# Window attention with keys and queries kept by channel, the even heads' scores of a block ahead of the odd heads'

**Profile.** The page is one execution under the profiler, slowest core; times in us unless marked ns, Lnnn a source line. Parts: engine busy times, 40 slices in busy tenths (PEclk is TensorE's granted clock), DMA queues, the critical chain, the costliest instruction groups (busy, mean ns, idle before and its releaser), DMA issues. The chain is left out here.

```text
span 1458.8 us, 45193 instructions; the slowest of 8 cores (1432.5 to 1458.8 us)
## 1 busy us (share of the span) xinstructions
PE 1241.5 (85%) x20313; PEld 1049.5 (72%) x20313; DVE 620.3 (43%) x1369; ACT 489.0 (34%) x1016; POOL 301.1 (21%) x299
## 2 busy tenths in 40 slices
PE   2789889999999999999999979985667547897497
PEld 2679878888988888888988947765555435677265
DVE  3654455445435435435433123108753344432353
ACT  3643434343333333333332133215210032332342
POOL 0243134303223213213211001005422010011200
PEclk9899999999999999999999989996655555755699
DMA  7501110110320220220211435200000284610131
GB/s 177 185 31 60 50 42 32 60 47 16 74 62 16 73 65 15 73 65 16 72 56 34 131 89 172 91 4 5 4 6 3 80 225 127 203 49 19 51 130 58
DMA packets 69246, 100.89 MB, mean 69 GB/s; under 512 B 11239, under 2 KB 49909, under 8 KB 68918
## 3 DMA queue, kind: packets, MB, share of 16 engines
q1 hardware_dynamic: 65568, 92.61, 21.8%
q0 software_dynamic: 2176, 5.03, 0.9%
q10 hardware_dynamic: 1310, 0.37, 0.1%
HBM read 83.58 MB, written 15.49 MB: 68 GB/s over the span
## 5 line engine op out<-in xcount | busy, mean ns | idle before, releaser
L1486 PE MATMUL p_pj<-p_w_high,p_x_high 128*128 128x264 f32 (+4 forms) x704 | 241.8, 344 | 1.4 <-DVE p_w_low L1882 1.4
L1486 PE MATMUL p_pj<-p_w_high,p_x_low 128*128 128x264 f32 (+4 forms) x704 | 221.2, 314 | 0.3 <-issue 0.3
L1486 PE MATMUL p_pj<-p_w_low,p_x_high 128*128 128x264 f32 (+4 forms) x704 | 221.3, 314 | 0.0
L1486 PE MATMUL p_pj<-p_x_high,p_w_high 128*128 128x256 f32 x512 | 153.7, 300 | 28.2 <-DVE p_w_low L1882 27.8
L1486 PE MATMUL p_pj<-p_x_high,p_w_low 128*128 128x256 f32 x512 | 145.4, 284 | 0.0
L1486 PE MATMUL p_pj<-p_x_low,p_w_high 128*128 128x256 f32 x512 | 145.2, 284 | 0.0
L1486 PEld LDWEIGHTS p_pj<-p_w_high,p_x_high 128*128 128x128 f32 (+1 forms) x704 | 132.0, 187 | 16.0 <-issue 1.2
L1486 PEld LDWEIGHTS p_pj<-p_w_high,p_x_low 128*128 128x128 f32 (+1 forms) x704 | 132.3, 188 | 10.1
L1486 PEld LDWEIGHTS p_pj<-p_w_low,p_x_high 128*128 128x128 f32 (+1 forms) x704 | 132.3, 188 | 7.9
L1486 PEld LDWEIGHTS p_pj<-p_x_high,p_w_high 128*128 128x128 f32 x512 | 98.0, 191 | 30.8 <-issue 28.0
L1486 PEld LDWEIGHTS p_pj<-p_x_low,p_w_high 128*128 128x128 f32 x512 | 98.4, 192 | 0.4
(11 more groups left out here) (580 smaller groups left out, 2553.9 us busy)
## 6 DMA issues: line engine op xcount, KB each, us to landing
p_x_raw<-in_x_fm SPq DMA_DIRECT2D x32, 512.0 KB, 5.3
p_x_rows<-in_x_rows SPq DMA_DIRECT2D x16, 1024.0 KB
work<-in_w_in SPq DMA_DIRECT2D x8, 1024.0 KB, 12.2
work<-in_w_in SPq DMA_DIRECT2D x12, 512.0 KB, 6.9
c_prev<-att_rows SPq DMA_DIRECT2D x24, 256.0 KB, 11.5
att_rows<-p_rows SPq DMA_DIRECT2D x20, 256.0 KB, 2.3
wo<-in_w_out SPq DMA_DIRECT2D x4, 1024.0 KB
c_own<-att_rows SPq DMA_DIRECT2D x8, 384.0 KB, 7.3
```

The costliest lines, as they stand in the source:

```text
L1486: last = mm(out, lhs[a], rhs[b], start=start and n == 0, stop=stop and n == 2)
```

**Timings so far.**

- time, median of 3 runs: 1468.81 us (1463.17 to 1534.15)
- profiled execution, its time and its span: 1460.55 us, 1458.8 us
- spans of the eight cores: 1432.5 to 1458.8 us
- busy, share of the span: PE, PEld, DVE, ACT, POOL: 85%, 72%, 43%, 34%, 21%
- mean granted TensorE clock, slowest core: 0.869
- window attention, first to last TensorE instruction: 1220 to 1339 us
- DMA, whole span: 100.89 MB, 69 GB/s

**Task.**

```python
A_PATTERNS = ((128, 1), (512, 4), (2048, 16))
def _dilated_band(q, k, v, slopes, dil, steps):
    # rows reordered into residue classes mod dil; blocks of 128 queries
    sc = jnp.einsum('znqhd,znkhd->znhqk', qb, kb)        # 4 heads of 64 channels
    sc = sc - slopes[:, None, None] * (dist * dil).astype(F32)
    sc = jnp.where(valid[None, :, None], sc, NEG_MASK)
    m = sc.max(-1)
    p = jnp.exp(sc - m[..., None])
    den = p.sum(-1)
    num = jnp.einsum('znhqk,znkhd->znqhd', p, vb)
# also returned: k_rows, v_rows (token by token) of the last 2048 positions
```

**Patch.** Keys are projected by channel (AK: channels x 256 tokens, two halves), values by token (AV), and queries of the own rows by channel, already scaled by 1/8. All keys (128 partitions x 2 x 2560) and queries lie in SBUF before the blocks begin; scores read them with a stride of the dilation. Blocks fetch values only. The own keys are transposed back once for the output, in two steps of four transposes. Dilation 16 uses one score product of 160 columns for each class (128 earlier keys, 32 own) and one value product of 32 rows for each class's own values. The score banks double, the score buffers are three, the ring is five, and the loads for the next stage are cut in pieces, one behind each fetch. The bias tables of dilation 16 change to match.

```diff
 # prefix: projection and taking
-                                "F1": (W_F, F_W, n), "I": (W_I, BW, n % KD), "A0": (W_ATT, 2 * BW, n),
-                                "A1": (W_ATT, 2 * BW, n)}[g]
+                                "F1": (W_F, F_W, n), "I": (W_I, BW, n % KD), "AK": (W_ATT, P, n % KD),
+                                "AV": (W_ATT + BW, BW, n % KD)}[g]
...
+                if g == "AK":                                            # VectorE
+                    done(tt(rows[:, 0, :].rearrange("p (a t) -> p a t", a=2),
+                            bank_of[g, s][:, :].rearrange("p (a t) -> p a t", a=2),
+                            rstd_row[:, s % 2:s % 2 + 1, :].broadcast_to([P, 2, TOKENS]), M), "keys_in")
...
 # own projection: gates by token, queries by channel
+                        elif groups[g][0] == "att" and tile is not None:
+                            lhs, rhs = h_parts[a][:, k, columns_of(tile)], w[b][:, k, BW:]
+                            out = pj[n % RING][:, 0:BW]
...
+                    nc.vector.scalar_tensor_tensor(queries[:, QUERIES.index(tile), :], pj[n % RING][:, :], D ** -0.5,
+                                                   rstd_row[:, :, :].rearrange("p s t -> p (s t)"), ALU.mult, ALU.mult)\
...
 # window attention: loads
-        self.own = sb("own", [P, ATT_RING, 3 * BW])
-        self.prev = sb("prev", [P, ATT_RING, GROUP_16, 2 * BW])
+        self.kT, self.qT = sb("kT", [P, 2, SPAN + OWN]), sb("qT", [P, 2, OWN])
+        self.own, self.prev = (sb(n, [P, ATT_RING, GROUP_16, BW]) for n in ("own", "prev"))
...
+            for b in blocks[RING:]:
+                ago(sp, "o_done", b, RING)
+                rows.fetch(sp, b)
+                if b.t - RING < 5:
+                    ahead(sp, b.t - RING)
...
 # window attention: TensorE
             def score(b):
-                x, per = b.t % 2, P // b.prevs
-                need(pe, "own_ready", b)
-                need(pe, "prev_ready", b)
+                x, width = b.t % 2, spans(b)[1]
+                if b.dil == 16:
+                    pe.wait_ge(far_in, 16 * rows.n_far)
+                ago(pe, "biased", b, 2)
                 for odd in range(2):
-                    if b.t:
-                        need(pe, "biased", blocks[b.t - 1], odd + 1)
                     for pair in range(2):
                         d, at = slice(odd * D, (odd + 1) * D), pair * 2 * P
-                        for c in range(b.prevs):
-                            qs = slice(c * per, (c + 1) * per)
-                            nc.tensor.matmul(s_ps[odd][qs, at:at + P], qT[d, x, pair, qs],
-                                             prev_kT[d, x, pair, c * P:(c + 1) * P], start=True, stop=True)
-                        last = nc.tensor.matmul(s_ps[odd][:, at + P:at + 2 * P], qT[d, x, pair, :],
-                                                own_kT[d, x, pair, :], start=True, stop=True)
-                    done(last, "s_done")
+                        for qs, q0, k0, n in b.groups():
+                            last = mm(s_ps[x][odd][qs, at:at + width],
+                                      qT[d, pair, q0:q0 + (n - 1) * b.dil + 1:b.dil],
+                                      kT[d, pair, k0:k0 + (width - 1) * b.dil + 1:b.dil], start=True, stop=True)
+                        if pair:
+                            done(last, "s_done")
...
             def weigh(b):
...
                 for h in range(H):
-                    out, v = o_ps[:, h * D:(h + 1) * D], slice(BW + h * D, BW + (h + 1) * D)
-                    for c in range(b.prevs):
-                        qs = slice(c * per, (c + 1) * per)
-                        nc.tensor.matmul(out[qs, :], PT[:, x, 2 * h, qs], prev[:, slot, c, v],
-                                         start=True, stop=False)
-                    last = nc.tensor.matmul(out, PT[:, x, 2 * h + 1, :],
-                                            own[:, slot, 2 * BW + h * D:2 * BW + (h + 1) * D],
-                                            start=False, stop=True)
+                    cols = slice(h * D, (h + 1) * D)
+                    for c, (qs, _, _, _) in enumerate(b.groups()):
+                        mm(o_ps[qs, cols], PT[:, x, 2 * h, qs], prev[:, slot, c, cols], start=True, stop=False)
+                        last = mm(o_ps[qs, cols], PT[0:width, x, 2 * h + 1, qs], own[0:width, slot, c, cols],
+                                  start=False, stop=True)
                 done(last, "o_done")
-            run((turn, score, turn_back, weigh))
+            run(((0, score), (1, keys_back), (2, turn_back), (3, weigh)))
```

More of the change, by code:

```diff
@@ L1133, in prefix_order @@
         for g in groups:
-            n = KD * (1 if g[0] in "FAE" else 2)
-            units += [(g, k, 2.0 if g[0] == "A" else 1.0) for k in range(n)]
+            n = KD * (1 if g[0] in "FE" else 2)
+            units += [(g, k, 1.0) for k in range(n)]
     total, spent, order, later = sum(u[2] for u in units), 0.0, [], {}
@@ L1449, in _ @@
                         fetch_channels(s + 1, half)
[L1450 to L1454, removed]
+                if name == "take AK":
+                    need(sp, "keys_in", s - KV_FROM)
+                    sp.dma_start(channels(io["att_rows"], (s - KV_FROM) * TOKENS, BW),
+                                 rows[:, 0, :].rearrange("p (a n) -> p a n", a=2)).then_inc(att_out[0], 16)
+                elif name == "take AV":
+                    need(sp, "values_in", s - KV_FROM)
+                    at = (s - KV_FROM) * TOKENS
+                    sp.dma_start(io["att_rows"][at:at + TOKENS, 2 * BW:3 * BW].rearrange("(t p) n -> p t n", p=P),
+                                 rows[:, 1, :].rearrange("p (t n) -> p t n", t=TILES)).then_inc(att_out[1], 16)
                 elif name.startswith("take") and s == SAMPLE_STEP:
@@ L1748, in take @@
                                 scale=rstd[:, s % 2, t:t + 1]), "vC_ready")
-                elif g[0] == "A":
-                    t = int(g[1])
-                    need(act, "att_ps", s - KV_FROM, t + 1)
+                elif g == "AV":
+                    need(act, "att_ps", s - KV_FROM)
                     if s > KV_FROM:
-                        act.wait_ge(att_out[t], 16 * (s - KV_FROM))
-                    done(do(rows[:, t, :], bank_of[g, s][:, :], ACT.Copy, scale=rstd[:, s % 2, t:t + 1]),
-                         "att_rows")
+                        act.wait_ge(att_out[1], 16 * (s - KV_FROM))
+                    for t in range(TILES):
+                        cols = slice(t * BW, (t + 1) * BW)
+                        done(do(rows[:, 1, cols], bank_of[g, s][:, cols], ACT.Copy, scale=rstd[:, s % 2, t:t + 1]),
+                             "values_in")
                 elif g[0] == "E":
@@ L2192, in project_own @@
         extra = sb("extra", [EXTRA, len(OWN_GROUPS) * OWN_GROUP])
-        att = [sb(f"att{n}", [P, 512]) for n in range(2)]
+        att, queries = [sb(f"att{n}", [P, BW]) for n in range(2)], sb("queries", [P, 2, OWN])
         last_rows = sb("last_rows", [CONV - 1, 3 * BW])
@@ L2198, in project_own @@
         groups = OWN_GROUPS
+        QUERIES = (-1, -2)
         units = [(g, n) for g, (kind, _) in enumerate(groups)
-                 for n in (range(OWN_GROUP // P) if kind == "fm" else range(1, NT + 1))]
+                 for n in (range(OWN_GROUP // P) if kind == "fm" else
+                           (*range(1, NT + 1), *QUERIES) if kind == "att" else range(1, NT + 1))]
         units = [u for g in range(len(groups)) for u in [v for v in units if v[0] == g] + [(g, None)]]
@@ L2234, in by_dve @@
         def by_dve(n):
-            return groups[units[n][0]][0] == "fm" and units[n][1] is not None
+            kind, tile = groups[units[n][0]][0], units[n][1]
+            return tile is not None and (kind == "fm" or tile in QUERIES)
         def wait_taken(eng, n):
@@ L2324, in _ @@
             pe.wait_ge(act_taken, sum(not by_dve(n) for n in range(len(units))))
-            pe.wait_ge(dve_taken, OWN_GROUP // P)
+            pe.wait_ge(dve_taken, sum(by_dve(n) for n in range(len(units))))
             pe.wait_ge(early, 48)
@@ L3284, in alibi_constants @@
         per = P // GROUP_16
-        place, same = q % per, q // per == k // per
-        own_dist, own_ok = place - k % per, same & (place >= k % per)
+        place = q % per
+        own_dist, own_ok = place - k, (k < per) & (place >= k)
         prev_dist = place + P - k
@@ L3318, in own_rows, with by_class, values, groups @@
             yield slice(0, P), dram[r:r + (P - 1) * self.dil + 1:self.dil, :]
[L3320 to L3328, removed]
+    def by_class(self, rows, step):
+        return rows.rearrange("(j r) n -> j r n", r=step)
+    def values(self, att_rows):
+        rows = att_rows[:, 2 * BW:3 * BW]
+        own, prev = rows[SPAN:, :], rows[0:SPAN, :]
+        if self.dil == 16:
+            at = slice(self.index * GROUP_16, (self.index + 1) * GROUP_16)
```

(139 more changed lines are left out.)

120 lines of the change are left out of this document (68 added, 52 removed).

**Estimate beforehand.** TensorE was taken to set the pace around the change; in window attention 22 + 6 + 9 - 2 - 3 = 32 us were to go, nearly all on the path, giving 1437 us, range 1408 to 1456.

**Outcome.** Faster: a run takes 0.86% less time than it did.

| | before | after |
|---|---|---|
| median of ten executions | 1465.86 us | 1448.53 us |
| ratio after/before, 95% interval | | 0.9914 (0.989 to 0.9938) |
| span of the profiled execution, slowest core | 1458.8 us (core 6) | 1449.1 us (core 0) |
| median over the eight cores: prefix projections, first to last | 834.7 | 840.4 us |
| ... from there to the end of the own projection | 123.6 | 127.9 us |

A forecast was written before the change was run, and what follows sets the result against it.

The forecast's parts named there:

- the allowance of 3 us for the weighing of dilation 16: Window attention: 3 us lost because one wide value product becomes four narrow ones alternating with others on the same columns.
- The score products of dilations 1 and 4: Window attention: no gain of their own counted; only the transposes of queries and keys were to go.
- the sum: Window attention: 22 + 6 + 9 - 2 - 3 = 32 us saved, nearly all on the path.
- The score products of dilation 16: Window attention: four products of 160 columns take 0.72 us, saving 0.58 us on each of 16 heads, 9 us.
- The slow read with a stride of 16: Window attention: strided keys and queries stream slowly; with early blocks at 1.2 GHz gives back 35 to 40 us.
- The transposes and the stall: Window attention: query and key transposes go, 22.3 us, and one stall, 6.1 us; turning own keys back costs 2 us.
- The stall of 6.1 us: Window attention: TensorE's one wait, for a block's key rows, goes since keys lie in SBUF ahead; 6.1 us.
- a clock that stays full for longer: Window attention: without the stall TensorE's clock may stay full for longer, worth 15 us more.
- The projections ahead of it: Before window attention: twice as many products of 256 columns and one PSUM read moved to VectorE, counted as nothing.

**Why the prediction was wrong.**

The forecast was 32 us less, 1437 us; measured was 12.6 us less (0.9914 of the kernel before, median 1448.53 us), inside the stated range but under half of the forecast gain.

**The step that failed: the allowance of 3 us for the weighing of dilation 16.** Weighing is the product of the probabilities with the values. The change cuts one wide value product of a head into four of 32 rows and sets each behind a product of 128 rows by 32 columns. The prediction saw that these alternate and gave 3 us for it. It is the main cause of the small gain, and it costs 24 us: the four blocks' weighings took 13.9 us before and 37.9 us after. With the products only put in another order, the four of one shape first and then the four of the other, they took 9 us, the attention stage fell from 92.9 to 65.0 us, and the kernel ran at 0.9735 of the kernel before (1417.69 us) instead of 0.9914.

**What costs is the change of shape.** From one change between 128x32 and 32x32 products to the next, 0.23 us passed at full clock and 0.35 us at half clock, whether one, two or four products of the same shape stood between them (0.23, 0.23 and 0.25 us at full clock). It is not that neighbours share columns: with the own products moved back by one class, so that no neighbours of unlike shape share any, every run of a shape still took 0.23 us, and with shapes made alike and the columns still shared, 32 products took 1.1 us at full clock instead of 7.8 to 11.2 at mixed and half clock. The Trainium skill, page "TensorEngine Tiling (Array Packing)", section Key Properties, says that changing the tiling mode, and not just the tile, drains TensorE. The traces here agree: a change of mode costs a step of 0.23 us, and a change of tile none that can be seen (32 products over four tiles in 1.1 us). The kernel before changed shape too, twice a head instead of eight times: at half clock a head took 0.99 us there, where four 128x32 products take 0.24 us with no change among them and one 128x128 product 0.41 us, so its two changes cost some 0.17 us each, an estimate from these rows.

**The score products of dilations 1 and 4 did better than forecast.** For them the prediction counted only the transposes as gone. In fact eight score records of 256 columns take less than sixteen of 128. In the kernel before, a block's scores of dilation 1 at half clock ran from 1305.91 to 1308.94 us:

```profile
1305.91 0.79 PE L3482 MATMUL c_s<-c_prev_kT,c_qT 64*128 64x128 f32 x2
...
1308.94 1.97 PE L3495 MATMUL c_p<-c_ident,c_sc 128*128 128x128 f32 x8
```

3.0 us, and after the change 2.0 us (1274.87 to 1276.89), 4 us in the four blocks of dilation 1. Of the four blocks of dilation 4 the first two, at half clock, fell from 3.0 to 2.05 us each; the other two ran at full clock and took 2.13 to 2.20 us, where such a block had taken 1.64 us at full clock before:

```profile
1245.63 2.20 PE L3547 MATMUL c_s<-c_kT,c_qT 64*128 64x256 f32 x8
1247.76 1.09 PE L3573 MATMUL c_p<-c_ident,c_sc 128*128 128x128 f32 x8
```

So these two lost 0.5 us each; the keys are read with a stride of 4 there, and that the stride is the reason is argued, not isolated. Over all eight blocks 5 us were gained that the sum lacked.

**The score products of dilation 16 came out as forecast, in part by luck.** Priced at half clock, a head was to go from 1.30 to 0.72 us, 9 us over 16 heads; measured were 15.6 us before and 5.7 us after, 10 us less. But after the change all four blocks ran them at full clock on every core (1.44 us a block), and before it only some did (3.07 us a block at full clock, 5.20 at half). At full clock throughout the saving would be 6.5 us, an estimate from these blocks. The slow read with a stride of 16 that the prediction feared did not show: 1.44 us a block is half of the 2.88 us priced at half clock.

**The transposes and the stall went nearly as forecast.** Transposes of queries and earlier keys are gone, and in the changed kernel TensorE waits for no DMA in the stage. The transposes were worth 17 us instead of 20, since the busy times in the sum overlap: by their starts they took 19.6 us, not 22.3, on the core that the sum was read from, and 18.6 us in the median. The stall of 6.1 us was that of the slowest core; over the cores it was 0.7 to 6.2 us. In the sum's own terms, medians over the cores from the starts of TensorE's instructions, one execution each:

| | forecast | before | after |
|---|---|---|---|
| transposes of queries and keys, own keys turned back | -20 us | 18.6 us | 1.5 us |
| idle time inside the stage | -6 | 5.7 | 1.3 |
| scores, dilation 16 | -9 | 15.6 | 5.7 |
| scores, dilations 1 and 4 | 0 | 21.5 | 16.5 |
| weighing, dilation 16 | +3 | 13.9 | 37.9 |
| weighing, dilations 1 and 4 | 0 | 21.1 | 15.8 |
| transposes of the probabilities | 0 | 17.9 | 14.9 |
| whole stage | -32 | 112.0 | 92.9 |

The lines add up to 21 us less, near the 19 us of the whole (medians need not add up exactly). One execution is a rough measure of such a line: in the kernel before with only its projections changed, the same attention code took 104.5 us instead of 112.0.

**The clock.** The prediction put 15 us more on a clock that stays full for longer. It was full for longer, but not throughout: over the stage the mean granted clock was 0.61 before and 0.74 after on the slowest cores, and in the changed kernel it fell from full to half within the long weighings (at 1268.9 us on core 0); why it falls there is not shown. What the clock gave can be read from the work whose products keep their shapes or nearly so, the last two lines of the table above the whole stage: 39.0 us before and 30.7 after, 8 us. With the products grouped this work took 30.3 us, and the stage was 47 us shorter than before. That the 32 us of the sum and the 15 us of the clock also make 47 is chance. By the same reading, line by line, it was 17 us in the transposes, 17 in the scores, 9 in the work just named, 5 in the weighing of dilation 16, which became cheaper than before instead of dearer, and hardly any in idle time (5.7 and 5.0 us; on the slowest core TensorE waited 4.1 us for a block's values).

**The projections ahead of it were counted as nothing; they took back up to 10 us.** Prefix steps with attention columns went from 54.61 to 54.95 us, 3 us in nine; 256-column products alone, put into the kernel before, give 2 of them. The rest of the prefix's 5.7 us lies in its first steps, which vary by as much from core to core in the kernel before. The own projection went from 123.6 to 127.9 us. Two things are seen in it. All eight cores had stretches at a granted clock of 0.81 there, 13 to 30 us a core; two of the six profiled executions show such stretches, the one before does not, and whether the change makes them likelier is open. And without them, in the runs with the value products grouped or moved by one class, the stage still took 124.5 to 128.8 us. On core 7 of the run with grouped products, the waits of TensorE in that stage:

```profile
PE a_pj L2347 <- DVE a_w_low L2445: 7.8, 1, 7.8
PE a_pj L2347 <- issue: 2.0, 1, 2.0
...
PE a_pj L2347 <- DVE a_h_low L2437: 0.5, 1, 0.5
```

The first of these was there before (7.7 us); the other two are new, and a stretch of 3.4 us at half clock follows them. It may be that the narrower first products run ahead of what they need, but for the wait of 2.0 us the trace names no cause, and no run isolates it. The seven cores of these two runs that show this half-clock stretch took 128.3 to 128.8 us, the nine others 124.5 to 126.9. The own mixers, whose code is unchanged, went from 166.9 to 169.9 us, but were at 163.7 us in the kernel before with only the 256-column products put in; nothing is laid to the change there.

That even heads' scores stand ahead of odd heads' explains none of the difference: the kernel before has the same order. Alternating them was not tried.

**What to carry to other kernels.**

When small TensorE products of two shapes are needed, count how often the shape changes from one instruction to the next, not how many products there are: issue all of one shape, then all of the other, which on this kernel took 28 us out of the attention stage for a reordering of one loop. Before pricing a split product, look in the trace for whether narrow products pass together (four in 0.37 us at half clock) and what stands between them. When a forecast is priced from rows at one clock, say which, since the same scores took 3.07 or 5.20 us a block here. And when the shapes of an earlier stage change, measure that stage as well: counted as nothing, it took back up to 10 us.

**What the runs showed of the hardware that I had not expected.**

- With float32 products that change between 128x32 and 32x32, a step from one change to the next takes 0.23 us at full and 0.35 us at half clock, with one product in it or two, and hardly more with four (0.25 and 0.37 us); 32 products of 128x32 by 64 columns passed in 1.1 us when the shape never changed.
- A float32 score record with 64 rows by 128 columns of weights takes 0.19 us at half clock with 128 moving columns (3.02 us for sixteen) and 0.25 us with 256 (2.02 us for eight): twice the columns, 1.3 times the time.
- The score products of dilation 4, whose operands are read with a stride of 4 float32 elements, did not gain from the full clock: a block's eight records took 2.05 us at half and 2.13 to 2.20 us at full clock, those of dilation 1 (no stride) 2.02 us at half and 1.07 us at full. Only the stride tells the two apart, but no run isolated it.
- The granted clock has a value besides 1.2 and 2.4 GHz: 0.8125 in the records. In the run with shapes made alike, cores 0, 1, 4 and 5 were at it for 135 to 140 us and cores 2, 3, 6 and 7 never, so it came in pairs of cores; in the changed kernel all eight cores had it. The Trainium skill, page "TensorE: Matmul & The Clock Gate", Part 1, describes a peak-current limit at 13/16 of the clock that takes a whole die. The value agrees with the records (13/16 is 0.8125); the extent does in the changed kernel, but not in the run with shapes made alike, where two of each die's four cores had it.
